# Query products spread between the experts, a top-k spread over two units, and the last tile finished in halves

### What is the reference?

```python
def peer_ffn(h, w_q, sub_keys, u_tab, v_tab):        # h: 512 x 1024, in blocks of 128 tokens
    q = (xb @ w_q).reshape(128, 8, 2, 128)           # 8 heads, two halves of a query
    sc = jnp.einsum('thad,hakd->thak', q, sub_keys)  # two times 128 key scores
    s_top, i_top = lax.top_k(sc, 16)
    cand_s = s_top[:, :, 0, :, None] + s_top[:, :, 1, None, :]
    cand_i = i_top[:, :, 0, :, None] * 128 + i_top[:, :, 1, None, :]
    s_fin, pos = lax.top_k(cand_s, 16)               # 16 experts for each token and head
    idx = jnp.take_along_axis(cand_i, pos, axis=-1)
    g = jax.nn.softmax(s_fin, axis=-1)
    act = jax.nn.gelu(jnp.einsum('td,ted->te', xb, u_tab[idx]), approximate=False)
    return jnp.einsum('te,ted->td', g * act, v_tab[idx])
...
x = x + ga_f * rmsnorm(peer_ffn(f, ...), post_ffn_g)
```

### What was edited?

Three things change. First, the queries of the next head: where `query_product` ran eight k-steps in one go after the experts 5 and 11 of a head's first tile, `query_step` runs one k-step after every second expert, from expert 3 of the last tile of the head before to expert 1 of the second tile (for head 1: one after each expert of unit 2). The halves of a query go into two banks, and the key scores are computed in two parts, after experts 5 and 11 of the second tile. Second, the four parts of the top-k of unit 5, which were all in unit 3, are two in unit 3 and two in unit 4, and the parts of unit 6 stand in the last three groups of unit 4. Third, the last unit's group of experts 8 to 12 is cut in two, the earlier tiles are finished elsewhere, and the last tile is added, squared, scaled and stored in two halves of 512 columns.

```diff
+FOURS = ((0, 4), (4, 8), (8, 12), (12, 16))
-LAST_GROUPS = ((0, 4), (4, 8), (8, 12), (12, 14), (14, 15), (15, 16))
+LAST_GROUPS = ((0, 4), (4, 8), (8, 10), (10, 12), (12, 14), (14, 15), (15, 16))
+GROUPS_OF = [FOURS] * (UNITS - 1) + [LAST_GROUPS]
+GROUPS_BEFORE = [sum(len(g) for g in GROUPS_OF[:n]) for n in range(UNITS)]
...
-         (((4, 0), (4, 1)), ((4, 2), (4, 3)), ((5, 0), (5, 1)), ((5, 2), (5, 3)))]
-TOPKS += [tuple(((n + 2, g),) for g in range(4)) for n in range(4, UNITS - 2)] + [((),) * 6] * 2
+         (((4, 0), (4, 1)), ((4, 2), (4, 3)), ((5, 0),), ((5, 1),)),
+         (((5, 2), (5, 3)), ((6, 0), (6, 1)), ((6, 2),), ((6, 3),))]
+TOPKS += [tuple(((n + 2, g),) for g in range(4)) for n in range(5, UNITS - 2)] + [((),) * 4] * 2
...
-        for t in range(NT):
+        for t in range(NT - 1):
             sp.wait_ge(s("y_ready"), t + 1)
             load(out_v[:, t, :], acc[:, t, :], "stored")
-        sp.wait_ge(s("stored"), NT * 16)
+        for half in range(2):
+            cols = slice(half * 512, (half + 1) * 512)
+            sp.wait_ge(s("y_ready"), NT + half)
+            load(out_v[:, NT - 1, cols], acc[:, NT - 1, cols], "stored")
+        sp.wait_ge(s("stored"), (NT + 1) * 16)
...
-        def query_product(h, a):
+        def query_step(h, i):
+            a, k = divmod(i, KT)
+            if i == 0:
+                keys_of(h, 4)
+            elif i == KT:
+                pe.wait_ge(s("keys_copied"), h + 1)
+            mm = pe.matmul(ps[:, 5 - a, :], wq_t[:, k, a * P:(a + 1) * P], fT[:, k, :], start=(k == 0), stop=(k == KT - 1))
+            if k == KT - 1:
+                mm.then_inc(s("q_proj"), 1)
+
+        def key_scores(h, a):
             if a == 0:
-                keys_of(h, 4)
-            else:
-                pe.wait_ge(s("q_copied"), 2 * (h + NT - 1) + 1)
-            product(ps[:, 5, :], lambda k: wq_t[:, k, a * P:(a + 1) * P], lambda k: fT[:, k, :]).then_inc(s("q_proj"), 1)
-        def key_scores(h):
-            pe.wait_ge(s("topk_done"), NT * h)
-            for a in range(2):
...
+                pe.wait_ge(s("topk_done"), NT * h)
+            pe.wait_ge(s("q_copied"), 2 * (h + NT - 1) + a + 1)
+            for t in range(NT):
+                last = pe.matmul(ps[:, 6 + a, t * P:(t + 1) * P], pqT[:, a, t * P:(t + 1) * P], keysT[:, a, :],
+                                 start=True, stop=True)
+            if a == 1:
+                last.then_inc(s("scored"), 1)
...
+                    if (n, e, half) == (UNITS - 1, TOPK - 1, 0):
+                        last.then_inc(s("half_summed"), 1)
...
                 elif n == 2:
-                    if e in (7, 15):
-                        query_product(1, e // 15)
-                    if e == 15:
-                        key_scores(1)
-                elif 1 <= h < PH - 1:
-                    if t == 0 and e in (5, 11):
-                        query_product(h + 1, e // 6)
-                    elif t == 1 and e == 5:
-                        key_scores(h + 1)
+                    query_step(1, e)
+                    if e == TOPK - 1:
+                        key_scores(1, 0)
+                        key_scores(1, 1)
+                step = TOPK * ((n + 1) % NT) + e - 3
+                if n >= NT - 1 and (n + 1) // NT < PH - 1 and step in range(0, 4 * KT, 2):
+                    query_step((n + 1) // NT + 1, step // 2)
+                if 1 <= h < PH - 1 and t == 1 and e in (5, 11):
+                    key_scores(h + 1, e // 6)
...
-                if (n, g) in ((2, 2), (3, 0)):
+                if (n, end) == (2, 8):
+                    copy_keys(1)
+                elif (n, end) in ((2, 16), (3, 4)):
                     copy_queries(1, n - 2)
-                elif 1 <= h < PH - 1 and t == 0 and g == 2:
-                    copy_queries(h + 1, 0)
-                elif 1 <= h < PH - 1 and t == 1 and g == 0:
-                    copy_queries(h + 1, 1)
+                elif n >= NT - 1 and t == NT - 1 and h + 2 < PH and end == 16:
+                    copy_keys(h + 2)
+                elif 1 <= h < PH - 1 and t < 2 and end == 12:
+                    copy_queries(h + 1, t)
...
         do(csig[:, 0:1], eps_t, ACT.Sqrt)
-        square_sum(3)
+        for half in range(2):
+            cols = slice(half * 512, (half + 1) * 512)
+            act.wait_ge(s("acc_added"), UNITS + half)
+            do(square_b[:, cols], acc[:, NT - 1, cols], ACT.Square, accum_out=half_ss[:, half:half + 1])
...
-                if n >= 4:
-                    for m, part in TOPKS[n][g]:
+                if n > NT and end % 4 == 0:
+                    for m, part in TOPKS[n][end // 4 - 1]:
                         topk(m, part)
                 weights(n, g)
...
-                if n < 4:
-                    for m, part in TOPKS[n][g]:
+                if n <= NT and end % 4 == 0:
+                    for m, part in TOPKS[n][end // 4 - 1]:
                         topk(m, part)
...
-                if g == 1 and n >= 1:
+                if end == (8 if n < UNITS - 1 else 4) and n >= 1:
                     accumulate(n - 1)
-                if (n, g) in ((UNITS - 2, 3), (UNITS - 1, 1), (UNITS - 1, 3)):
-                    finish(2 * (n - (UNITS - 2)) - (1 if g == 1 else 0))
+                if (n, end) in ((UNITS - 2, 8), (UNITS - 2, 16), (UNITS - 1, 10)):
+                    finish(2 if n == UNITS - 1 else end // 16)
...
-        accumulate(UNITS - 1)
-        finish(NT - 1)
+        for half in range(2):
+            cols = slice(half * 512, (half + 1) * 512)
...
+            tt(acc[:, NT - 1, cols], acc[:, NT - 1, cols], ps[:, 2 * ((UNITS - 1) % 2) + half, :], ALU.add)\
+                .then_inc(s("acc_added"), 1)
+        dve.drain()
+        tt(f_sb[:, NT - 1, :], acc[:, NT - 1, :], row_gf, ALU.mult)
+        dve.wait_ge(s("y_rms"), NT)
+        dve.reciprocal(rstd[:, NT - 1:NT], rms[:, NT - 1:NT])
+        dve.drain()
+        for half in range(2):
+            cols = slice(half * 512, (half + 1) * 512)
+            stt(acc[:, NT - 1, cols], f_sb[:, NT - 1, cols], rstd[:, NT - 1:NT], x1[:, NT - 1, cols], ALU.mult, ALU.add)\
+                .then_inc(s("y_ready"), 1)
```

More of the change, by code:

```diff
@@ L58 @@
 PDK = 256
-NSLOTS, GROUP, NDIAG = 11, 4, 8
-GROUPS = ((0, 4), (4, 8), (8, 12), (12, 16))
-LAST_GROUPS = ((0, 4), (4, 8), (8, 12), (12, 14), (14, 15), (15, 16))
+NSLOTS, NDIAG = 11, 8
 UNITS = (T // P) * PH
+FOURS = ((0, 4), (4, 8), (8, 12), (12, 16))
+TWOS = tuple((e, e + 2) for e in range(0, 16, 2))
+LAST_GROUPS = ((0, 4), (4, 8), (8, 10), (10, 12), (12, 14), (14, 15), (15, 16))
+GROUPS_OF = [FOURS] * (UNITS - 1) + [LAST_GROUPS]
+GROUPS_BEFORE = [sum(len(g) for g in GROUPS_OF[:n]) for n in range(UNITS)]
 LAG_W = (NT - 1) * P
@@ L765, in _ @@
         tile_scores(1)
-        def query_product(h, a):
-            if a == 0:
-                keys_of(h, 4)
-            else:
-                pe.wait_ge(s("q_copied"), 2 * (h + NT - 1) + 1)
-            product(ps[:, 5, :], lambda k: wq_t[:, k, a * P:(a + 1) * P], lambda k: fT[:, k, :]).then_inc(s("q_proj"), 1)
-        def key_scores(h):
-            pe.wait_ge(s("topk_done"), NT * h)
-            for a in range(2):
[L780 to L786, removed]
+        def query_step(h, i):
[8 more added lines that the diff above has]
+        def key_scores(h, a):
+            if a == 0:
+                pe.wait_ge(s("topk_done"), NT * h)
[5 more added lines that the diff above has]
+                last.then_inc(s("scored"), 1)
         def weighted_sum(n):
@@ L1108, in _, with copy_keys @@
         copy_q(1)
+        def copy_keys(h):
+            act.wait_ge(s("keys_turned"), h + 1)
+            do(keysT, ps[:, 4, 0:256].rearrange("p (a n) -> p a n", a=2)).then_inc(s("keys_copied"), 1)
         def copy_queries(h, a):
-            if a == 0:
-                act.wait_ge(s("keys_turned"), h + 1)
-                do(keysT, ps[:, 4, 0:256].rearrange("p (a n) -> p a n", a=2)).then_inc(s("keys_copied"), 1)
             act.wait_ge(s("q_proj"), 2 * (h + NT - 1) + a + 1)
-            do(pqT[:, a, :], ps[:, 5, :]).then_inc(s("q_copied"), 1)
-        def groups_of(n):
-            return GROUPS if n < UNITS - 1 else LAST_GROUPS
+            do(pqT[:, a, :], ps[:, 5 - a, :]).then_inc(s("q_copied"), 1)
         def square_sum(t):
@@ L1132, in unit @@
                 soft_exp(n)
-            for g, (first, end) in enumerate(groups_of(n)):
+            for g, (first, end) in enumerate(GROUPS_OF[n]):
                 four = slice(first, end)
@@ L1136, in unit @@
                 do(gel[:, b, four], dots[:, b, four], ACT.Gelu).then_inc(s("gelu_done"), 1)
-                if (n, g) in ((2, 2), (3, 0)):
+                if (n, end) == (2, 8):
+                    copy_keys(1)
+                elif (n, end) in ((2, 16), (3, 4)):
                     copy_queries(1, n - 2)
-                elif 1 <= h < PH - 1 and t == 0 and g == 2:
-                    copy_queries(h + 1, 0)
-                elif 1 <= h < PH - 1 and t == 1 and g == 0:
```

(63 more changed lines are left out.)

### What did one profiled run look like?

One profiled execution on the slowest core, in us unless ns is written; L12 is line 12 of the kernel. 1 busy time (PEld: TensorE's weight loads), 2 busy tenths in 40 slices (PEclk: granted clock), 3 DMA queues, 4 the chain that ended last, 5 costly groups with the idle time before them and its releaser, 6 DMA issues.

```text
span 2273.9 us, 23894 instructions
## 1 busy us (share of the span) xinstructions
PE 1988.5 (87%) x8169; PEld 1229.9 (54%) x8169; DVE 1368.7 (60%) x3078; ACT 601.7 (26%) x1435; POOL 826.2 (36%) x586
## 2 busy tenths in 40 slices
PE   5999989999989899989798897898887887887886
PEld 3888878888879897544343343343333333333332
DVE  4422135545547542776867767777767777767766
ACT  4211123333333311332222122222222221212223
POOL 0432223113114231444444444444444344454442
PEclk8999999999989999999899999999999998999999
DMA  7111121221212132699999999999999999999997
GB/s 305 56 56 56 47 93 68 81 111 65 75 56 75 61 113 107 269 393 401 390 399 422 421 421 421 414 407 421 414 420 421 403 422 422 381 412 421 421 422 298
DMA packets 87748, 628.85 MB, mean 277 GB/s; under 512 B 9857, under 2 KB 11745, under 8 KB 13537
## 3 DMA queue, kind: packets, MB, share of 16 engines
q0 software_dynamic: 73728, 536.90, 57.2%
q1 hardware_dynamic: 13920, 90.71, 10.6%
HBM read 625.48 MB, written 2.10 MB: 276 GB/s over the span
## 4 chain that ended last, share of the span: by engine, by line
PE 56%; DMA 27%; DVE 11%; ACT 2%; issue 2%; DVEq 1%; POOL 0%; SPq 0%; ACTq 0%
PE ps L797 15%; DMA region_ab<-in_peer_uv,wring 10%; DMA work<-in_peer_uv,wring 9%; PE ps L424 9%; PE ps L431 8%; PE ps L433 8%; PE ps L432 8%; DMA wring<-in_peer_uv,wring 5%; PE ps L743 2%; PE ps L579 2%; DMA region_u<-in_peer_uv,wring 2%; DVE region_ab L1551 1%; DVE work L1551 1%; DMA region_u<-in_w_mod 1%; PE ps L609 1%
## 5 line engine op out<-in xcount | busy, mean ns | idle before, releaser
L1620 POOL DMA_INDIRECT work<-in_peer_uv,wring x188 | 215.6, 1147 | 316.1 <-PE ps L797 242.1
L1620 POOL DMA_INDIRECT region_ab<-in_peer_uv,wring x186 | 221.1, 1188 | 264.0 <-PE ps L797 246.7
L1551 DVE CUSTOM_DVE_ANT_0 work<-work,region_z 128x1024 f32<-128x1024 f32 x188 | 227.8, 1225 | 116.9 <-DMA work<-in_peer_uv,wring 110.2
L1551 DVE CUSTOM_DVE_ANT_0 region_ab<-region_ab,region_z 128x1024 f32<-128x1024 f32 x186 | 225.3, 1225 | 112.6 <-DMA region_ab<-in_peer_uv,wring 105.8
L827 ACT ACTIVATE wring<-wring 128x4 f32<-128x4 f32 (+2 forms) x162 | 33.6, 207 | 707.6 <-DVE wring L1551 707.2
L797 PE MATMUL ps<-work,wring 128*128 128x512 f32 x380 | 186.8, 640 | 38.3 <-ACT wring L827 38.3
L797 PE MATMUL ps<-region_ab,tables 128*128 128x512 f32 x380 | 184.0, 631 | 34.8 <-ACT tables L827 34.7
L797 PE MATMUL ps<-work,tables 128*128 128x512 f32 x372 | 183.5, 640 | 35.2 <-ACT tables L827 35.2
L797 PE MATMUL ps<-region_ab,wring 128*128 128x512 f32 x364 | 176.5, 633 | 31.0 <-ACT wring L827 31.0
L431 PE MATMUL ps<-w_slots,u_hi 128*128 128x256 f32 (+1 forms) x416 | 144.9, 348 | 16.8 <-DVE w_slots L1229 8.3
L1620 POOL DMA_INDIRECT wring<-in_peer_uv,wring x92 | 109.4, 1189 | 128.2 <-PE ps L797 120.5
(11 more groups left out here) (249 smaller groups left out, 3956.6 us busy)
## 6 DMA issues: line engine op xcount, KB each, us to landing
region_z<-in_w_mod SPq DMA_DIRECT2D x16, 1024.0 KB, 4.9
wring<-in_w_ret SPq DMA_DIRECT2D x8, 1024.0 KB, 7.4
region_ab<-in_w_branch SPq DMA_DIRECT2D x8, 1024.0 KB, 4.9
wring<-in_w_q SPq DMA_DIRECT2D x8, 1024.0 KB, 6.4
region_z<-in_w_gate SPq DMA_DIRECT2D x7, 1024.0 KB, 4.8
wring<-in_w_diff SPq DMA_DIRECT2D x4, 1536.0 KB, 8.0
tables<-in_w_diff SPq DMA_DIRECT2D x4, 1536.0 KB, 7.8
wring<-in_w_mod SPq DMA_DIRECT2D x2, 2048.0 KB, 15.2
```

The source lines that it names most:

```text
L1551: dve.tensor_tensor_reduce(rows, rows, f_sb[:, t, :], 1.0, 0.0, ALU.mult, ALU.add, dots[:, b, e:e + 1]).then_inc(s("dots_done"), 1)
L1620: pool.indirect_dma_start(out=slot[i % NSLOTS], out_offset=None, in_=peer_uv[:, :], in_offset=bass.IndirectOffsetOnAxis(ap=idxs[:, n % NT, ...
```

### How fast was the old version?

| | before |
|---|---|
| median of 3 runs | 2278.21 us |
| the profiled execution | 2276.06 us |
| its span in the trace | 2273.9 us |
| PE busy | 1988.5 us, 87% of the span |
| VectorE busy | 1368.7 us, 60% |
| GpSimd busy | 826.2 us, 36% |
| ScalarE busy | 601.7 us, 26% |
| queue of the gathers | 73728 packets, 536.90 MB |

### What did the forecast say?

The prediction took the gather, with full DMA engines at 422 GB/s or 2.49 us per block, as the bound; 10.5 + 3 + 3 + 2 = 18.5 us off 2278.2 gave 2259.7, predicted as 2260 us, 2249 to 2271 in eight of ten cases.

### Faster or slower?

About level: a run takes 0.35% less time than it did.

The changed kernel takes 2268.39 us (median of 7 runs, 2267.25 to 2270.00) against 2278.21 us: a ratio of 0.9965, 95% interval 0.9956 to 0.9975, or 8.0 us less (5.7 to 10.0). It is faster, but by 8.0 us where 18.5 were forecast; the time lies inside the range of 2249 to 2271 us, near its upper end.

A forecast was written before the change was run, and what follows sets the result against it.

The forecast's parts named there:

- the tail: At the end, after the gather: cutting the last unit's third group wins 3 us, the last tile in halves about 2.
- its largest term: At 1460, 1800 and 1960 us: spreading the query products wins back 10.5 of the 12.3 us missing against 422 GB/s.
- The step that failed: Gather from about 930 us: only stretches below 422 GB/s, where TensorE does query products in one go, can be won.
- Expert time on TensorE: In the gather: query steps raise TensorE's 1.94 us per expert to 2.37, still under the gather's 2.49 us per block.
- The strongest way to the other side: In the gather: clock staying at 0.91 makes 2.60 us per expert, losing about 22 us, 2288 us; slower given 0.05.
- The early stretch: At 1100 to 1160 us: spreading unit 5's top-k and the query steps wins 3 of 6.8 us.

The follow-up runs named there:

- the tail alone: The kernel before with only the change's third part (last unit's group cut, earlier tiles finished elsewhere, last tile in halves): 2271.81 us against 2276.61, ratio 0.9975.

### Why was the prediction right about the tail and wrong about the gather?

**The main cause.** The change as a whole took 8.0 us off (ratio 0.9965), and the tail alone, put into the kernel before, took 5.7 us off (0.9975). The spread query products and the moved top-k together brought some 2 us, not surely different from nothing, because the gather is paced by one of the sixteen DMA engines, and the lumps of query work (a head's two query products, each in one go) hardly ever delayed that one. The last gathered row (a block of 128 expert rows, 1.05 MB) landed at 2258.2 us before, at 2257.7 after, and at 2259.6 with the tail alone. That the time still fell inside the forecast range owes much to the range's width of 22 us: its largest term, 10.5 of 18.5 us, hardly came.

**The step that failed** is the first one: that only stretches in which the gather falls below 422 GB/s can be won, so that the 12.3 us missing there could mostly (10.5) be had back. GB/s is the sum over sixteen engines. A row counts when its slowest engine has landed, and that engine ran 4 to 5.5 us behind the median engine (the middle of a row's sixteen landings) when a late lump came. At the first product of the last lump the median engine lost 4.4 us while the slowest went on at 2.5 us per row, and its distance shrank from 5.5 to 1.0 us. The lump let fifteen engines wait that were ahead anyhow. Only the second product, with that distance used up, took some 1.9 us from the slowest engine too. Over the four units (16 gathered rows each) with a late lump it took 173.0 us before and 171.0 after: 2.0 us won where 10.5 were forecast. After the change the fifteen stay ahead: from about 1400 us to the end the sixteenth is 4.6 to 7.3 us behind the median in nine rows of ten, and up to 10.1 us beside a weight transfer. Slots come back that much later, and the others get their pauses in small pieces (392 GB/s at 1680 to 1740, 403 at 2020 to 2080) where TensorE has time to spare; that the first causes the second is argued from the landings, not tried. Over rows 96 to 496, by the slowest engine, the gather took 1022.4 us before and 1024.9 after. That the lumps were mostly absorbed was also seen with the weight transfers left out of the kernel before: the median engine then took 42.3 to 43.2 us in the lumps' units, the slowest 40.6 to 40.8 in three of them and 41.5 in the first, where other units take 39.8 or 40.7.

**Why that engine is behind.** It falls back by 0.9 to 1.0 us at a time, on 8192-byte instruction packets that come once per 128 VectorE instructions. With 2208 more instructions on VectorE (17 packets) the kernel took 18 us longer than the changed one, and the slowest engine stepped back 34 times instead of 17; with 1920 more on SyncE (15 packets) it took no longer. A small part of the 18 us may be VectorE's own delay, 0.66 us per dot product where no wait hides it; no run had that alone. The Trainium skill says in "Runtime: NRT & Kernel Launch", section "Instruction fetch mechanics", that the sequencer drives its own DMA queue to fetch the next instructions, in blocks of 16 KiB or 256 instructions, and that the cost of a block boundary is mostly hidden. The traces agree with the queue, but VectorE's packets here are half that block, 8192 bytes per 128 instructions. Hidden the cost is for VectorE, of whose idle time from 1300 to 2200 us only 0.9 us has no cause in the trace, but not for the DMA engine, which falls back by about 0.95 us. The packet's own record is 0.31 to 0.33 us long, and why the step is three times that stays open. The Trainium skill says in "DMA: Bandwidth & Descriptors", section "Why a DMA increments its semaphore by 16 and not by 1", that the engines finish independently and only the full 16 means that all has landed; the sixteen landings per row, 5.1 to 10.6 us apart from 1420 us on after the change (6.4 in the median), agree.

**Expert time on TensorE: right.** The prediction added 0.43 us of query steps to 1.94 us per expert and put the sum of 2.37 under the gather's 2.49. From 1400 to 2000 us TensorE was busy 503.5 us for 234 experts gathered, 2.15 us each; with steps beside half of the experts the prediction's figures make 2.16. With seven eighths of the query steps left out TensorE was busy 33 us less in 600, the gather kept its 415 GB/s, and the time fell by about 3 us, within the intervals. The strongest way to the other side, matmuls held at a granted clock of 0.91 that overrun the 2.49 us, did not come; the clock was 0.95 in that stretch.

**The early stretch: right in size.** Spreading the top-k and the query steps was to win 3 of the 6.8 us missing at 1100 to 1160 us. Units 0 to 5, the first 96 rows, took the slowest engine 263.1 us before and 259.4 after, 3.7 us less, and the rate in that stretch rose from 374 to 399 GB/s. With the tail alone these units took 263.0 us. The slowest engine was not yet far behind there (mostly 1 to 2 us), so a stall of TensorE or VectorE could reach it; which of the two spreadings helped was not told apart. Of these 3.7 us 2.5 were gone again by row 496. Some 1.2 of them are the first output store of 512 KB, which the new tail issues at 2200 instead of 2221 us, so that rows 491 and 492 took the slowest engine 6.2 instead of 5.0 us; the rest was not settled.

**The tail: right.** Cutting the last unit's third group was to win 3 us and the halves 2. The tail alone took 5.7 us off. With the whole change TensorE's last matmul ended at 2261.96 instead of 2265.2, 3.2 us earlier, since experts 8 and 9 could start at 2245.92 instead of 2249.66; from there to the end it took 6.1 instead of 8.7 us. More was not to be had, as the last row came only at 2257.7: the chain of the kernel after runs through that transfer, not through TensorE's backlog.

### What carries over to other kernels?

Where many DMA engines carry one transfer, find the pace from the last of a row's landings, not from GB/s: a hole in the mean rate costs only what it takes from the slowest engine. A thin rest of 1/16 in the DMA share after the bulk was the mark of such an engine here. In this gather, which fills the DMA engines, VectorE's instruction count was a cost too, and cutting VectorE's instructions may be worth more than freeing TensorE; that was not tried here.

### What was not expected of the hardware?

One DMA engine of sixteen fell mostly 4.6 to 7.3 us behind the median; it steps back by about 0.95 us at each 8192-byte packet of VectorE's instructions, one packet in 51 to 64 us. Over rows 96 to 496, 400 rows at 2.49 us are 996 and four weight transfers of 2.8 us are 11; of the 18 us left of 1024.9, 17 such steps make up 16 and one output store 1.2. And 1.18 MB of weights beside a full gather cost 2.5 to 3.4 us each by the times, 3.0 to 3.1 by the slowest engine's rows, no less than their bytes' share of 2.8 us, though from 1200 us on nothing waits for them.
